# Gate and up of a chunk by seven block products for eight, with GpSimd forming the weight sums and one gate product

## The chip, the cores and the metric

The kernel runs on one core of a Trainium2 chip, as one program without loops on the host. Its time is the device time in microseconds from start to end of an execution, as the median of several. TensorE (PE) multiplies, VectorE (DVE), ScalarE (ACT) and GpSimd (POOL) work on data in SBUF; GpSimd does not read PSUM here; SyncE (SP) issues the loads.

## The reference, cut to what matters

Two layers of a trunk. In each, a SwiGLU feed-forward network (FFN), a token mixer and a second FFN work on 768 tokens (256 of context, 512 latent) of width 1024. The change touches the FFNs alone.

```python
def swiglu(h, wg, wu, wd):
    return (jax.nn.silu(h @ wg) * (h @ wu)) @ wd

def ffn_sub(h, m, sub, j, p):
    y = swiglu(sandwich_in(h, m, sub, p), p['w_gate'][j], p['w_up'][j], p['w_down'][j])
    return sandwich_out(h, y, m, sub, p, 0.5)
```

D_MODEL is 1024, D_FF 2752 = 21.5 chunks of 128. In the last layer the second FFN computes only the 512 latent tokens.

## The kernel before

Everything is kept transposed: features on the 128 partitions, tokens on the free axis, in two halves of 384 tokens (256 in the last FFN). Products have float32 accuracy out of three matmuls in fp32r: every operand is split in a high half (rounded to fp32r) and a low half (the rest), and `three` adds high x high, high x low and low x high. The normed input is `hn` (high and low, 8 blocks of 128 features), the weights come as tiles of 1024 columns: SP loads one into one of four `raw` slots, ScalarE copies the high half into `wsp` (`w_hi`, L892), VectorE subtracts to get the low half (`w_lo`, L1334; in the tails GpSimd, L784, by `split_by_pool`). `wsp` holds two tiles; a tile is converted two tiles ahead of its use, and its high half waits until TensorE is done with the tile whose place it takes.

An FFN runs over chunks of 128 columns of D_FF in three groups, `GROUPS = [(0, 6), (6, 8), (14, 8)]`. The first two chunks are made in the head, beside the norm of the input. The others: for each chunk a gate tile, then an up tile, each against both token halves, 8 blocks of features by 3 matmuls: a unit of 24 matmuls into one PSUM bank (banks 0 and 1 for gate, 2 and 3 for up). `silu_done` frees a gate bank, `amul_done` an up bank. ScalarE takes Silu of the gate out of PSUM into `sg2` (L999), VectorE multiplies it with up into `af2` (L1509), ScalarE copies the high half to `aT` (L1004), VectorE subtracts the low half (L1513). The last half chunk shares one tile between gate and up. After the up stretch of a group comes its down stretch: 8 tiles of `w_down`, each against both token halves with as many blocks as the group has chunks, summed by VectorE in `yF` (L1458, L1461). The last group's down stretch is two passes of 8 single units, one per token half, and beside the second (the tail) run the norms: squares on ScalarE (L914), their sums on GpSimd (L775), and post and pre norm on VectorE (L1415, L1422, L1441, L1446).

Every engine has its own program in the order that is written out by hand, and they meet at counting semaphores. Also on VectorE, in the order of `mod_plan`, stands the modulation: `silu(c) @ w_mod` as 32 units of 4 pieces; a piece is four operations over 512 columns (`mod_tiles`, L1356 and L1359), a unit ends with 8 transposes on TensorE (`mod_turn`, L1951) and two reductions (`mod_reduce`, L1366). GpSimd has nothing to do between the head of an FFN and its tail.

The FFNs are (l, j): layer l, first or second. By the trace the up stretches begin at 44, 1096, 1664 and 2641 us.

## Time and profile before

| what | value |
|---|---|
| median of 3 runs | 3056.74 us (3053.74 to 3060.01) |
| span of the profiled execution | 3053.8 us |
| its own device time | not measured apart from the span; the median above is 2.9 us over the span |
| TensorE busy | 2912.8 us, 95% |
| VectorE, ScalarE, GpSimd busy | 1639.7, 1017.2, 329.7 us |
| mean granted clock of TensorE | 0.979 of 2.4 GHz |

A row of instructions gives the line of the kernel, engine, operation, tile written <- tiles read, shapes and count. Matmuls are pipelined, so the mean duration of one (325 ns) is longer than the distance to the next. The same holds in part for VectorE: the next operation starts before the record of the last one has ended.

### The profile page before, as it was taken

The page shows a single profiled execution, that of the slowest core. Times are in us where ns is not written, and L with a number is a line of the kernel's source. Part 1 is how long each engine was busy: PE and PEld are TensorE (multiplying, and loading weights), DVE is VectorE, ACT ScalarE, POOL GpSimd, SP SyncE. Part 2 cuts the span into 40 slices and gives each one's busy share as a digit, 9 for nine tenths or more (in the row PEclk, how much of TensorE's full clock was granted, in tenths as well). Part 3 has the DMA queues.
Part 4 walks back from the last instruction along what each step waited for, and adds up shares of the span by engine and source line. Part 5 has one row for each costly group of instructions (what it writes and reads, how often), then busy time and mean ns, then how long its engine had stood idle before and what let it go on. Part 6 is the DMA issues. An engine that isn't in the chain of part 4 may idle for free. (4 is left out here: it accounts for less than half of the span.)

```text
span 3053.8 us, 48883 instructions
## 1 busy us (share of the span) xinstructions
PE 2912.8 (95%) x17780; PEld 2769.2 (91%) x17780; DVE 1639.7 (54%) x2869; ACT 1017.2 (33%) x1714; POOL 329.7 (11%) x323
## 2 busy tenths in 40 slices
PE   6999999999998899999999999999999998899997
PEld 6999999979876889999999899999988876899997
DVE  4576565666346563465336676545566446643334
ACT  4212112444436352221224312212353545532233
POOL 2000000320003150000005000000150002500002
PEclk8999999999999999999999999999999999999999
DMA  6444444332200232344324344424432200433333
GB/s 230 126 130 124 117 126 136 111 87 63 70 8 32 61 95 59 97 124 116 83 63 121 106 125 125 123 73 134 117 107 63 85 14 26 131 96 98 93 94 111
DMA packets 457428, 297.61 MB, mean 97 GB/s; under 512 B 35342, under 2 KB 412532, under 8 KB 457276
## 3 DMA queue, kind: packets, MB, share of 16 engines
q1 hardware_dynamic: 454352, 288.92, 32.7%
q10 hardware_dynamic: 2924, 6.70, 0.6%
q8 instruction: 91, 1.49, 0.2%
q14 instruction: 61, 0.50, 0.1%
HBM read 293.23 MB, written 2.32 MB: 97 GB/s over the span
## 5 line engine op out<-in xcount | busy, mean ns | idle before, releaser
L1889 PE MATMUL ps<-hn,wsp 128*128 128x384 f32 (+1 forms) x3136 | 1029.7, 328 | 33.5 <-DVE hn L1422 20.2
L1890 PE MATMUL ps<-hn,wsp 128*128 128x384 f32 (+1 forms) x3136 | 1020.9, 326 | 0.0
L1891 PE MATMUL ps<-hn,wsp 128*128 128x384 f32 (+1 forms) x3136 | 1020.5, 325 | 0.0
L1334 DVE TENSOR_TENSOR wsp<-raw,wsp 128x1024 fp32r<-128x1024 f32 x364 | 451.5, 1240 | 459.8 <-ACT wsp L892 459.7
L1889 PEld LDWEIGHTS ps<-hn,wsp 128*128 128x128 f32 x3136 | 596.7, 190 | 47.8 <-issue 21.6
L1890 PEld LDWEIGHTS ps<-hn,wsp 128*128 128x128 f32 x3136 | 597.5, 191 | 0.0
L1891 PEld LDWEIGHTS ps<-hn,wsp 128*128 128x128 f32 x3136 | 597.1, 190 | 0.0
L892 ACT ACTIVATE wsp<-raw 128x1024 fp32r<-128x1024 f32 x404 | 425.1, 1052 | 486.3 <-PE ps L1891 458.1
L1889 PE MATMUL ps<-aT,wsp 128*128 128x384 f32 (+1 forms) x1344 | 439.3, 327 | 15.2 <-DVE wsp L1334 11.2
L1890 PE MATMUL ps<-aT,wsp 128*128 128x384 f32 (+1 forms) x1344 | 434.9, 324 | 0.0
L1891 PE MATMUL ps<-aT,wsp 128*128 128x384 f32 (+1 forms) x1344 | 434.6, 323 | 0.0
L775 POOL TENSOR_TENSOR scr<-scr 128x384 f32<-128x384 f32 (+1 forms) x168 | 175.0, 1045 | 2014.2 <-ACT scr L914 2003.8
L1359 DVE SCALAR_TENSOR_TENSOR macc<-modw,silc,macc 128x512 f32<-128x512 f32 x448 | 303.5, 744 | 0.0
L1889 PEld LDWEIGHTS ps<-aT,wsp 128*128 128x128 f32 x1344 | 254.3, 189 | 20.2 <-issue 13.7
L1890 PEld LDWEIGHTS ps<-aT,wsp 128*128 128x128 f32 x1344 | 254.3, 189 | 0.0
L1891 PEld LDWEIGHTS ps<-aT,wsp 128*128 128x128 f32 x1344 | 254.1, 189 | 0.0
L1004 ACT ACTIVATE aT<-scr 128x384 f32 (+5 forms) x160 | 79.7, 498 | 508.3 <-DVE scr L1509 508.3
L1509 DVE TENSOR_TENSOR scr<-ps,scr 128x384 f32<-128x384 f32 (+3 forms) x176 | 92.2, 524 | 252.7 <-PE ps L1891 247.7
L999 ACT ACTIVATE scr<-ps 128x384 f32<-128x384 f32 (+3 forms) x160 | 74.5, 466 | 427.6 <-PE ps L1891 427.6
L1513 DVE TENSOR_TENSOR aT<-scr,aT 128x384 f32 (+5 forms) x176 | 92.4, 525 | 140.9 <-ACT aT L1004 131.8
L784 POOL TENSOR_TENSOR wsp<-raw,wsp 128x1024 fp32r<-128x1024 f32 x38 | 90.9, 2392 | 83.3 <-ACT wsp L892 82.9
L1461 DVE TENSOR_TENSOR yF<-ps,yF 128x384 f32 (+1 forms) x64 | 33.6, 524 | 114.5 <-PE ps L1891 114.5
(231 smaller groups left out, 2968.9 us busy)
## 6 DMA issues: line engine op xcount, KB each, us to landing
modw<-in_w_mod SPq DMA_DIRECT2D x144, 512.0 KB, 4.2
raw<-in_ffn_w_gate SPq DMA_DIRECT2D x188, 256.0 KB, 3.5
raw<-in_ffn_w_up SPq DMA_DIRECT2D x188, 256.0 KB, 4.1
raw<-in_ffn_w_down SPq DMA_DIRECT2D x64, 448.0 KB, 3.4
raw<-in_w_in SPq DMA_DIRECT2D x96, 256.0 KB, 3.0
raw<-in_ffn_w_down SPq DMA_DIRECT2D x64, 256.0 KB, 4.1
raw<-in_w_out SPq DMA_DIRECT2D x64, 256.0 KB, 3.1
raw<-in_ffn_w_down SPq DMA_DIRECT2D x64, 192.0 KB, 3.6
```

What stands on the lines that cost most here:

```text
L775: pool.tensor_tensor(acc[post][:, 0:w], acc[post][:, 0:w], sq2[i % NSQ][:, 0:w], ALU.add).then_inc(acc_done, 1)
L784: pool.tensor_tensor(wsp[:, cs, 1, 0:width], raw[:, slot, 0:width], wsp[:, cs, 0, 0:width].bitcast(F32), ALU.subtract).then_inc(wlo_done, 1)
L892: act.activation(wsp[:, cs, 0, 0:width], raw[:, slot, 0:width], ACT.Copy).then_inc(whi_done, 1)
L999: act.activation(sg2[n][lo:P, 0:w], ps[0:P - lo, n, 0:w], ACT.Silu).then_inc(silu_done, 1)
L1004: act.activation(aT[lo:P, 0, kc, a:a + w], af2[n][lo:P, 0:w], ACT.Copy).then_inc(ahi_done, 1)
L1334: dve.tensor_tensor(wsp[:, cs, 1, 0:width], raw[:, slot, 0:width], wsp[:, cs, 0, 0:width].bitcast(F32), ALU.subtract).then_inc(wlo_done, 1)
L1359: ins = dve.scalar_tensor_tensor(out=macc[:, v], in0=w, scalar=silc[:, v, k:k + 1], in1=macc[:, v], op0=ALU.mult, op1=ALU.add)
L1509: dve.tensor_tensor(af2[b][lo:P, 0:w], ps[lo:P, bank, 0:w], sg2[b][lo:P, 0:w], ALU.mult).then_inc(amul_done, 1)
L1513: dve.tensor_tensor(low, af2[b][lo:P, 0:w], aT[lo:P, 0, kc, a:a + w].bitcast(F32), ALU.subtract).then_inc(alo_done, 1)
L1889: pe.matmul(dst, w(0), x(0), start=first, stop=False)
L1890: pe.matmul(dst, w(0), x(1), start=False, stop=False)
L1891: return pe.matmul(dst, w(1), x(0), start=False, stop=last)
```

## The change

An FFN has four groups, `[(0, 5), (4, 5), (9, 5), (14, 7)]`. The first group takes the half chunk in and is computed as before; in the very first FFN the next two groups as well. All other groups (58 chunks in all) compute gate and up of a chunk by seven products of 12 matmuls in place of eight: the blocks are gate and up against the two halves of the features, and the two halves of the features against the two token halves.

- GpSimd: `sums_of_inputs` makes four sums of input blocks once per FFN (40 operations of a token half's width, the results are split by ScalarE and VectorE into `tA`, `tD` and the place of the late half of `hn`); `sums_of_weights` makes four sums of 512 columns per chunk, one in place in `raw`, and the product of Silu and up for the late token half.
- ScalarE: high halves of seven operands of 512 columns per chunk, the first product copied out of PSUM to `p1`, Silu from SBUF.
- VectorE: low halves of the seven operands, seven sums of products (`comb_done` counts them), the early product, two low halves of the activation.
- TensorE: 84 matmuls for 96, in four operand places of 512 columns (`operand_slot`) and banks 0 to 3; a product waits for the sum that frees its bank.
- The residual stream `xT` gives its place to `tD`: ScalarE's queue writes it to HBM (`spill`) at the start of an FFN and reads it back after the last up stretch.
- The modulation pieces stand at other steps (`MOD_AT`). All loops of the FFNs and last passes are written out. A raw tile's place is free when all seven operands of its chunk are split.

```diff
-GROUPS = [(0, 6), (6, 8), (14, 8)]
-GMAX = 8
+GROUPS = [(0, 5), (4, 5), (9, 5), (14, 7)]
+UP_TILES = [5, 10, 10, 14]
+SLOTS, OWN_SLOTS = 7, 5
+QUARTERS = 7
+def classical_groups(l, j): return 3 if (l, j) == (0, 0) else 1
...
+def operand_slot(G, m):
+    return (m + min(m // QUARTERS, 1 if G == 5 else 3)) % 4
...
+MOD_AT = {
+    (0, 0): {(0, UP): [2, 2, 0], (0, DOWN): [1] * KD, (1, UP): [2, 2, 4, 2, 2], (1, DOWN): [1] * KD,
+             (2, UP): [2, 2, 4, 2, 2], (2, DOWN): [1] * KD, (3, UP): [1, 1, 1, 1, 0, 0, 0]},
+    (0, 1): {(0, DOWN): [1] * KD, (1, UP): [1, 1, 1, 1, 0], (1, DOWN): [1] * KD, (2, UP): [1, 1, 1, 1, 0],
+             (2, DOWN): [1] * KD, (3, UP): [1, 1, 1, 1, 0, 0, 0]},
+}
+MOD_AT[1, 0] = MOD_AT[0, 1]
...
+        spill = nc.dram_tensor("spill", (P, KD, T), F32).ap()
+        tD = overlay("tD", [P, 2, 2, KD // 2, HW], F32R)
...
+            def sums_of_inputs(l, j):
...
+                def put(k, dst, a, b, op, of):
+                    if of:
+                        pool.wait_ge(tsum_done, base + 4 * (of - 1) + k + 1)
+                    pool.tensor_tensor(dst[:, k, 0:w], a, b, op).then_inc(tsum_done, 1)
+                pool.wait_ge(hlo_done, KD * (pre_event(l, 2 * j, 1) + 1))
+                f1, f2, f4 = tF[:, 0], tF[:, 1], tF[:, 2]
+                for k in range(h):
+                    put(k, f1, late(0, k), low(0, k), ALU.subtract, 0)
...
+                def second_product(i):
+                    pool.wait_ge(silu_done, q0 + 2 * i + 4)
+                    pool.tensor_tensor(af2[1][:, 0:w], af2[1][:, 0:w], sg2[1][:, 0:w], ALU.mult).then_inc(amul_done, 1)
+                for i in range(G):
+                    tg, tu = t0 + 2 * i, t0 + 2 * i + 1
+                    gate, up = raw[:, tg % RAW], raw[:, tu % RAW]
+                    if i == 0:
+                        pool.wait_ge(tlo_done, 4 * (2 * l + j + 1))
+                        pool.wait_ge(wlo_done, splits_before(t0 - 2) + RAW)
+                    pool.wait_ge(raw_in[tg % RAW], 32 * (tg // RAW + 1))
+                    pool.wait_ge(raw_in[tu % RAW], 32 * (tu // RAW + 1))
+                    if i > 0:
+                        pool.wait_ge(wlo_done, e0 + QUARTERS * (i - 1) + 4 + RAW)
+                    pool.tensor_tensor(wsum[:, 0], up[:, 0:W], up[:, W:2 * W], ALU.add).then_inc(wsum_done, 1)
+                    pool.wait_ge(wsum_done, s0 + 4 * i + 1)
+                    pool.tensor_tensor(wsum[:, 1], wsum[:, 0], gate[:, 0:W], ALU.subtract).then_inc(wsum_done, 1)
+                    pool.tensor_tensor(up[:, 0:W], gate[:, 0:W], up[:, 0:W], ALU.subtract).then_inc(wsum_done, 1)
+                    pool.wait_ge(wsum_done, s0 + 4 * i + 2)
+                    if i > 0:
+                        pool.wait_ge(wlo_done, e0 + QUARTERS * (i - 1) + 7 + RAW)
+                    pool.tensor_tensor(wsum[:, 2], gate[:, W:2 * W], wsum[:, 1], ALU.subtract).then_inc(wsum_done, 1)
+                    if i > 0:
+                        second_product(i - 1)
+                second_product(G - 1)
...
+            def operand_hi(t0, G, m):
+                i, q = m // QUARTERS, m % QUARTERS
+                tg, tu = t0 + 2 * i, t0 + 2 * i + 1
+                z, W = operand_slot(G, m), KD // 2 * P
+                gate, up = raw[:, tg % RAW], raw[:, tu % RAW]
+                src = (gate[:, 0:W], wsum[:, 1], up[:, 0:W], wsum[:, 0], gate[:, W:2 * W], up[:, W:2 * W], wsum[:, 2])[q]
+                act.wait_ge(raw_in[tg % RAW], 32 * (tg // RAW + 1))
+                act.wait_ge(raw_in[tu % RAW], 32 * (tu // RAW + 1))
+                if q in (1, 2, 3, 6):
+                    act.wait_ge(wsum_done, seven_sums(t0) + 4 * i + {3: 1, 1: 2, 2: 3, 6: 4}[q])
+                act.wait_ge(unit_done, operand_free(t0, G, m))
...
+                def seven(t0, G, i, g):
...
+                    act.wait_ge(unit_done, u0 + 1)
+                    if c > 0:
+                        act.wait_ge(comb_done, 7 * c - 2)
+                    act.activation(p1[:, 0:w], ps[:, 0, 0:w], ACT.Copy).then_inc(part_out, 1)
+                    ahead(m0 + 4)
+                    ahead(m0 + 5)
+                    ahead(m0 + 6)
+                    ahead(m0 + 7)
+                    act.wait_ge(comb_done, 7 * c + 5)
+                    act.activation(sg2[0][:, 0:w], sg2[0][:, 0:w], ACT.Silu).then_inc(silu_done, 1)
+                    ahead(m0 + 8)
+                    ahead(m0 + 9)
+                    if g == len(GROUPS) - 1 and i == OWN_SLOTS:
+                        act.wait_ge(mod_sum, mods_after(l, j))
+                    act.wait_ge(amul_done, q + 3)
+                    act.activation(aT[:, i, 0, a0:a0 + w], af2[0][:, 0:w], ACT.Copy).then_inc(ahi_done, 1)
+                    act.wait_ge(comb_done, 7 * c + 7)
+                    act.activation(sg2[1][:, 0:w], sg2[1][:, 0:w], ACT.Silu).then_inc(silu_done, 1)
+                    ahead(m0 + 10)
+                    act.wait_ge(amul_done, q + 4)
+                    act.activation(aT[:, i, 0, a1:a1 + w], af2[1][:, 0:w], ACT.Copy).then_inc(ahi_done, 1)
...
+                def seven(t0, G, i, g):
...
+                    low(m0 + 4)
+                    dve.wait_ge(part_out, c + 1)
+                    dve.wait_ge(unit_done, u0 + 2)
+                    dve.tensor_tensor(p16[:, 0:w], ps[:, 1, 0:w], p1[:, 0:w], ALU.add).then_inc(comb_done, 1)
+                    low(m0 + 5)
+                    dve.wait_ge(unit_done, u0 + 3)
+                    dve.wait_ge(comb_done, 7 * c + 1)
+                    dve.tensor_tensor(p167[:, 0:w], ps[:, 2, 0:w], p16[:, 0:w], ALU.add).then_inc(comb_done, 1)
+                    low(m0 + 6)
+                    dve.wait_ge(unit_done, u0 + 4)
+                    dve.tensor_tensor(p16[:, 0:w], ps[:, 3, 0:w], p16[:, 0:w], ALU.add).then_inc(comb_done, 1)
+                    dve.wait_ge(comb_done, 7 * c + 2)
+                    dve.wait_ge(ahi_done, q)
+                    dve.tensor_tensor(af2[1][:, 0:w], ps[:, 3, 0:w], p167[:, 0:w], ALU.add).then_inc(comb_done, 1)
+                    low(m0 + 7)
+                    dve.wait_ge(unit_done, u0 + 5)
+                    dve.wait_ge(amul_done, q + 2)
+                    dve.tensor_tensor(sg2[0][:, 0:w], ps[:, 0, 0:w], p1[:, 0:w], ALU.add).then_inc(comb_done, 1)
+                    reduce_last()
+                    mods(g, UP, i)
+                    low(m0 + 8)
+                    dve.wait_ge(unit_done, u0 + 6)
+                    dve.tensor_tensor(af2[0][:, 0:w], ps[:, 2, 0:w], p167[:, 0:w], ALU.add).then_inc(comb_done, 1)
+                    low(m0 + 9)
+                    dve.wait_ge(silu_done, q + 3)
+                    dve.wait_ge(comb_done, 7 * c + 6)
+                    dve.tensor_tensor(af2[0][:, 0:w], af2[0][:, 0:w], sg2[0][:, 0:w], ALU.mult).then_inc(amul_done, 1)
+                    dve.wait_ge(unit_done, u0 + 7)
+                    dve.tensor_tensor(sg2[1][:, 0:w], ps[:, 3, 0:w], p16[:, 0:w], ALU.add).then_inc(comb_done, 1)
+                    low(m0 + 10)
+                    dve.wait_ge(ahi_done, q + 1)
+                    dve.tensor_tensor(aT[:, i, 1, a0:a0 + w], af2[0][:, 0:w], aT[:, i, 0, a0:a0 + w].bitcast(F32),
+                                      ALU.subtract).then_inc(alo_done, 1)
+                    dve.wait_ge(ahi_done, q + 2)
+                    dve.tensor_tensor(aT[:, i, 1, a1:a1 + w], af2[1][:, 0:w], aT[:, i, 0, a1:a1 + w].bitcast(F32),
+                                      ALU.subtract).then_inc(alo_done, 1)
...
+                def seven(t0, G, i, g):
...
+                    if i == 0:
+                        pe.wait_ge(amul_done, q + 2)
+                        pe.wait_ge(tlo_done, 4 * (2 * l + j + 1))
+                    else:
+                        pe.wait_ge(comb_done, 7 * c - 2)
+                    product(t0, G, m0, 0, lambda p, k: hn[:, p, k, a0:a0 + w])
+                    product(t0, G, m0 + 1, 1, lambda p, k: tD[:, 0, p, k, 0:w])
+                    if i > 0:
+                        pe.wait_ge(comb_done, 7 * c - 1)
+                    product(t0, G, m0 + 2, 2, lambda p, k: hn[:, p, k, a1:a1 + w])
+                    if i > 0:
+                        pe.wait_ge(comb_done, 7 * c)
+                    product(t0, G, m0 + 3, 3, lambda p, k: tA[:, p, k, 0:w])
+                    turn_last()
+                    pe.wait_ge(part_out, c + 1)
+                    product(t0, G, m0 + 4, 0, lambda p, k: hn[:, p, K + k, a0:a0 + w])
+                    pe.wait_ge(comb_done, 7 * c + 2)
+                    product(t0, G, m0 + 5, 2, lambda p, k: tD[:, 1, p, k, 0:w])
+                    pe.wait_ge(comb_done, 7 * c + 4)
+                    product(t0, G, m0 + 6, 3, lambda p, k: hn[:, p, K + k, a1:a1 + w])
```

## Rows read from the trace of the kernel before

**Rows 1.** The page's busy times and shares by engine.
```profile
PE 2912.8 (95%) x17780; PEld 2769.2 (91%) x17780; DVE 1639.7 (54%) x2869; ACT 1017.2 (33%) x1714; POOL 329.7 (11%) x323
```

**Rows 2.** TensorE's waits: total us, times, longest.
```profile
PE ps L1889 <- DVE wsp L1334: 24.1, 16, 4.7
```

**Rows 3.** Windows over up and down stretches; the last one of the second FFN.
```profile
core 0: us, PE busy (x) PEld busy (x) DVE busy (x) ACT busy (x) POOL busy (x), PEclk, DMA share, GB/s
1465.40:1590.20 124.80, 124.80 (x722) 124.80 (x721) 35.32 (x46) 28.44 (x44) 0.00 (x0) 1.00 0.23 63
2760.20:2851.00 90.80, 90.80 (x770) 90.80 (x769) 32.78 (x47) 27.73 (x47) 0.00 (x0) 1.00 0.34 97
1397.00:1464.70 67.70, 67.70 (x397) 67.63 (x396) 41.47 (x61) 8.91 (x9) 0.00 (x0) 1.00 0.44 124
1128.70:1184.00 55.30, 53.43 (x309) 53.14 (x308) 18.56 (x24) 16.59 (x26) 0.00 (x0) 1.00 0.25 72
```

**Rows 4.** VectorE's operations by shape, whole span: busy us, mean ns, idle.
```profile
L1513 DVE TENSOR_TENSOR aT<-scr,aT 128x384 f32 x108 | 60.3, 559 | 94.8 <-ACT aT L1004 94.8
L1513 DVE TENSOR_TENSOR aT<-scr,aT 128x256 f32 x36 | 15.3, 426 | 28.0 <-ACT aT L1004 28.0
```

**Rows 5.** VectorE in order of time: start, us, operation.
```profile
165.81 0.56 DVE L1458 COPY yF<-ps 128x384 f32 x1 [0.92 <-PE ps L1891]
166.29 2.73 DVE L1359 SCALAR_TENSOR_TENSOR macc<-modw,silc,macc 128x512 f32<-128x512 f32 x4
...
262.42 1.23 DVE L1334 TENSOR_TENSOR wsp<-raw,wsp 128x1024 fp32r<-128x1024 f32 x1 [0.24 <-ACT wsp L892]
263.56 2.73 DVE L1359 SCALAR_TENSOR_TENSOR macc<-modw,silc,macc 128x512 f32<-128x512 f32 x4
```

**Rows 6.** ScalarE's operations by shape, whole span.
```profile
L892 ACT ACTIVATE wsp<-raw 128x1024 fp32r<-128x1024 f32 x404 | 425.1, 1052 | 486.3 <-PE ps L1891 458.1 <-PE ps L1962 26.9 <-DMA raw<-in_ffn_w_up 0.6
L1004 ACT ACTIVATE aT<-scr 128x384 f32 x108 | 56.7, 525 | 388.0 <-DVE scr L1509 388.0
L1004 ACT ACTIVATE aT<-scr 128x256 f32 x36 | 15.0, 418 | 83.0 <-DVE scr L1509 83.0
```

**Rows 7.** GpSimd's operations by shape, whole span.
```profile
L784 POOL TENSOR_TENSOR wsp<-raw,wsp 128x1024 fp32r<-128x1024 f32 x38 | 90.9, 2392 | 83.3 <-ACT wsp L892 82.9
L775 POOL TENSOR_TENSOR scr<-scr 128x256 f32<-128x256 f32 x42 | 34.7, 830 | 390.5 <-ACT scr L914 388.5
L850 POOL TENSOR_TENSOR otok<-otok,hh 128x512 f32<-128x512 f32 x3 | 3.8, 1274 | 12.6 <-DVE hh L1827 12.6
```

**Rows 8.** VectorE and GpSimd in order of time, where they overlap.
```profile
39.51 0.17 DVE L1383 TENSOR_TENSOR colt<-modT,vecA 128x16 f32<-128x16 f32 x1
39.72 0.92 DVE L1385 SCALAR_TENSOR_TENSOR gcol<-colt,vecA 128x16 f32<-128x16 f32 x1
39.61 0.99 POOL L775 TENSOR_TENSOR scr<-scr 128x384 f32<-128x384 f32 x1 [2.86 <-ACT scr L914]
...
1109.05 1.01 DVE L1441 TENSOR_TENSOR ps<-yM,ps 128x384 f32<-128x384 f32 x2
1112.65 1.93 DVE L1334 TENSOR_TENSOR wsp<-raw,wsp 128x1024 fp32r<-128x1024 f32 x1 [1.54 <-ACT wsp L892]
1112.48 1.02 POOL L775 TENSOR_TENSOR scr<-scr 128x384 f32<-128x384 f32 x1
1113.64 1.79 POOL L775 TENSOR_TENSOR scr<-scr 128x384 f32<-128x384 f32 x1
```

**Rows 9.** TensorE in order of time, last down pass of (0, 1).
```profile
1601.62 0.68 PE L1889 MATMUL ps<-aT,wsp 128*128 128x384 f32 x1 [1.94 <-DVE wsp L1334]
1602.10 0.52 PE L1890 MATMUL ps<-aT,wsp 128*128 128x384 f32 x1
1602.42 0.52 PE L1891 MATMUL ps<-aT,wsp 128*128 128x384 f32 x1
...
1604.98 0.36 PE L1890 MATMUL ps<-aT,wsp 128*128 128x384 f32 x1
```

More of the change, by code:

```diff
@@ L691, in ffn @@
-                        t0 += KD
-                assert t0 == ffn_tile0(l, j) + FFN_TILES
+                        for s in range(KD):
+                            down(down_tile0(l, j, g) + KD * n + s, g, s)
+                            load_mods(l, j, g, DOWN, s)
             def mixer(l):
@@ new lines, in chunk @@
+                def chunk(t, q, k, half=False):
+                    lo = OVER if half else 0
+                    for n, (a, w) in enumerate(hv):
+                        act.wait_ge(unit_done, units_before(t) + n + 1)
+                        act.wait_ge(amul_done, q + n + 1)
+                        act.activation(sg2[n][lo:P, 0:w], ps[0:P - lo, n, 0:w], ACT.Silu).then_inc(silu_done, 1)
+                    next_hi(t, down_width(t + 2))
+                    for n, (a, w) in enumerate(hv):
+                        act.wait_ge(amul_done, q + n + 3)
+                        act.activation(aT[lo:P, k, 0, a:a + w], af2[n][lo:P, 0:w], ACT.Copy).then_inc(ahi_done, 1)
+                    if not half:
+                        next_hi(t + 1, down_width(t + 3))
@@ L1571, in ffn @@
-                    t0 += KD
+                    t0 = down_tile0(l, j, g)
+                    for s in range(KD):
+                        d = d0 + 2 * s
+                        unit = units_before(t0 + s) + 1
+                        down_evac(unit, s, hv, 0, None if g == 0 else d - DOWN_OUT + 3)
+                        reduce_last()
+                        mods(g, DOWN, s)
+                        down_evac(unit + 1, s, hv, 1, None if g == 0 else d - DOWN_OUT + 4)
+                        if s == 0 and g == classical_groups(l, j) - 1:
+                            input_lo(hn[:, 1, 0:KD // 2, late], hn[:, 0, 0:KD // 2, late], tS, w, 4)
+                        ahead(t0 + s)
@@ L1988, in last_pass @@
                 q = ffn_pair0(l, sub // 2) + 2 * NCH
[L1989 to L1991 removed]
+                for dt in range(KD):
+                    last_output(l, sub, 0, dt, dt, active(q, GROUPS[-1][1], 0) if dt == 0 else None)
                 pe.wait_ge(alo_done, q + 2)
@@ new lines, in mods, with turn_last, chunk @@
+                def mods(g, phase, step):
+                    to_turn.extend(u for u, q in mod_pieces(l, j, g, phase, step) if q == 3)
+                def turn_last():
+                    while to_turn:
+                        mod_turn(to_turn.pop())
+                def chunk(t, q, first, half):
+                    for wi, freed in ((0, silu_done), (1, amul_done))[:1 if half else 2]:
+                        pe.wait_ge(wlo_done, splits_before(t + wi) + 1 + RAW)
+                        for n, (a, w) in enumerate(hv):
+                            pe.wait_ge(freed, q + 1 + max(n, first))
+                            output(2 * wi + n, (t + wi) % 2, KD, a, w, normal)
@@ new lines, in ffn @@
+                for g, (c0, G) in enumerate(GROUPS):
+                    t0 = up_tile0(l, j, g)
+                    if g < classical_groups(l, j):
+                        for i in range(3 if g == 0 else G):
+                            chunk(t0 + 2 * i, pairs_before(l, j, g) + 2 * i + (4 if g == 0 else 0),
+                                  1 if g == 0 else 0, g == 0 and i == 2)
+                            mods(g, UP, i)
+                            turn_last()
+                    else:
+                        for i in range(G):
+                            seven(t0, G, i, g)
+                            mods(g, UP, i)
```

553 lines of the change are left out of this document (335 added, 218 removed).

## The prediction, made before the change was run

> **What bounds the kernel now.** I read the page's shares first, then who TensorE waits for, then windows over the feed-forward networks (FFNs), then single operations on the other engines. TensorE is busy 95% of the span, VectorE 54%, ScalarE 33%, GpSimd 11% [rows 1]. Its longest wait in total is 24.1 us, for VectorE's low halves of weights [rows 2]. In the gate and up stretches it never stops: 720 matmuls of 384 columns in 124.80 us, 0.1733 us each, and 768 of 256 columns in 90.80 us, 0.1182 us each, at the full granted clock, which is the 2.4 GHz level [rows 3]. The reader is to see that one matmul less there is 0.17 or 0.12 us less, as long as the other engines keep up, and that GpSimd is idle in all of these stretches. A chunk (128 columns of gate and of up, both token halves) is 96 matmuls now: 16.64 us at 384 columns, 11.35 at 256.
>
> **What is removed.** Four matrix blocks on either side give eight products of 12 matmuls; the change makes seven. That is 12 matmuls less in 58 chunks: 7 in the first FFN (its last group alone), 17 in each of the others. 41 chunks have 384 columns (12 x 0.1733 = 2.08 us each, 85.3), 17 have 256 (1.42 each, 24.1): 109.4 us, if TensorE stays at its pace of 14.56 and 9.93 us a chunk.
>
> **What is added on VectorE.** Back to back it issues faster than the durations say: a 384-column operation is followed after 0.48 us, four 512-column modulation steps take 2.73 us (0.66 each), a 1024-column split is followed after 1.14 [rows 5]. The line through 384 and 1024 gives 0.61 for 512 columns, and 256 columns are 0.13 below 384, as in the durations [rows 4]: 0.35. A chunk had two splits of 1024 and four operations of 384: 4.2 us. It gets seven splits of 512 (4.27), seven sums of products out of PSUM, one product and two low halves of the activation (ten by 0.48): 9.07 us, or 7.8 at 256 columns. Alone that is under TensorE's 14.56 and 9.93, and so it is with a modulation piece (2.7 us, and a reduction on every fourth, 0.3 on average).
>
> **What is added on GpSimd, and the port.** Per chunk: four sums of weights of 512 columns, 1.27 us each by the row of that shape, and one product of 384 (1.0) or 256 columns (0.83, waits in it); 6.1 us [rows 7, 8]. This is the part that decides. A split on VectorE that started 0.17 us into a GpSimd operation took 1.93 us in place of 1.23; the GpSimd operation that came into that split took 1.79 in place of 1.02; a VectorE operation with both inputs in SBUF and 16 columns took 0.92 beside GpSimd, where its like took 0.17; and VectorE operations with one input in PSUM run at 0.5 us each beside GpSimd, undisturbed [rows 8]. So the two take turns whenever both read SBUF with two inputs. On VectorE these are the seven splits, the product, the two low halves and the modulation steps, not the seven sums. The 1.93 also says for how long: 0.70 of the 0.85 us that GpSimd's record still had. So a weight sum keeps the port 1.27 - 0.15 = 1.12 us. The Trainium skill (SBUF — State Buffer, Who interferes with whom) has the same rule, that a VectorE instruction with two SBUF inputs contends with a GpSimd instruction that reads SBUF, but lets the loser wait for the whole instruction. By its letter each of five turns is 0.15 us dearer; that is a rival below.
>
> **A middle chunk, step by step.** I follow VectorE from its seventh sum to the next one.
> Own issue: 9.07. Behind the seventh sum it must wait for ScalarE's Silu, then for ScalarE's next high half (0.63 for 512 columns, between the rows of 384 and 1024 [rows 6]), while GpSimd's product holds the port: 1.5 us. Behind the fifth sum it waits for Silu and the high half of the eighth operand: 1.2. Then the weight sums: each starts while VectorE sums from PSUM or idles, and holds the next split. If GpSimd gets the port whenever it waits: 1.12, 1.12, 0.65, 0.28; if VectorE does: 1.12, 0.65, 0.65, 0.26. So 2.7 to 3.2. Sum 14.45 to 14.95 us. With a modulation piece, which fills the 1.2: 16.2 to 16.7. At 256 columns: 7.8 + 1.1 + 1.1 + 3.2 to 3.6 = 13.2 to 13.6; I take 13.4. Which engine gets the port no row shows, so I take the middle: 14.7, 16.45.
> So with a piece the change gives 0.2 us of its 2.1, and at 256 columns it costs 2.0 us a chunk. Queued behind VectorE's held splits are its sums, which free the PSUM banks of the products, and TensorE waits for both.
> The first chunk of a group starts with VectorE free and the last has no weight sums to make for the next: TensorE's own 14.56 (256 columns: 10.6 and 9.9). TensorE's queue takes about 1.2 us of lag per group at 384 columns, none at 256.
> 384 columns, four groups of 5: 14.6 + 3 x 16.45 + 14.6 - 1.2 = 77.4 for 83.2; three of 7: 14.6 + 3 x 16.45 + 2 x 14.7 + 14.6 - 1.2 = 106.8 for 116.5. Gain 23 + 29 = 52 us.
> 256 columns: two groups of 5: 10.6 + 3 x 13.4 + 9.9 = 60.7 for 56.8; one of 7: 87.5 for 79.5. Loss 16.
>
> **Input sums.** 40 GpSimd operations per FFN, 1.0 us each [rows 8], from the last normed input (in the second FFN at 1128.7) to the end of the first group's up stretch (its first loaded chunk begins at 1142.3, and 240 matmuls are 41.6 us: 1184), a window of 55.3 us [rows 3]. In it VectorE has about 16.7 us of two-input operations (nine splits by 1.14, ten low halves by 0.48, one conversion; an estimate from rows 5), which GpSimd must let pass: 56.7 of 56.8 us (1.5 of slack in the first down tile). It fits, with nothing to spare, behind TensorE's work; with that cover gone each us over is one lost. In the first FFN four modulation pieces more make it some 5 us late. The three conversions of the sums (ScalarE 1.3, VectorE 1.65 us each) fall on the first down tiles and cost about 3.
>
> **Edges and the rest.** Now a FFN loses about 5 us where up turns into the last down pass: a wait of 1.94 us, then the clock at its lower level (1.2 GHz, a matmul every 0.32 us) until 1604.98 [rows 9], and smaller ones. After, each of up to four edges waits for the last sum, split (0.74) and low half of the last chunk, about 3.3 us, against 2.1 us of matmuls that don't need them, and VectorE is late by then: 2 to 2.5 each. 9.5 for 5, in three FFNs, less in the first; with the 5 above +23 us in all (0 to 40). The tail passes have 21 matmuls a tile for 23, and are held by the norms in part: +4. One more group costs 16 sums out of PSUM on VectorE per FFN, with 5.2 us of TensorE per tile against 0.48 x 2 + 0.74 + 3.0 of VectorE: hidden, as in the 67.70 us stretch, where the work per tile is no smaller [rows 3]. The copy of the stream to HBM and back is 3.1 MB each way, issued from ScalarE's queue far ahead; the DMA engines are at 0.23 to 0.44 here: nothing.
>
> **Sum.** 3053.8 (the span of the profiled execution) - 52 + 16 + 23 + 4 = 3044.8; the median of the runs is 2.9 above that span, so 3048 us, 0.3% under before. The measurement tells 0.2% (6 us) from nothing.
>
> **Rivals.**
> TensorE keeps its pace. GpSimd's sums slip into VectorE's waits. For it: 9.07 and 6.1 fit into 14.56. Against: the turns in rows 8, and 15.2 + waits don't fit. 3056.7 - 109.4 + 27 = 2974. Chance 0.13.
> The clock falls in every middle round. TensorE idles 1.9 us in a round with a piece and 3.4 at 256 columns, and 1.94 was enough to lose 1.55 us [rows 9]. 38 middle rounds: up to 59 us, in part hidden since VectorE is behind: 3048 + 33 = 3081, at most 3107. Slower. It decides when the idle time comes in one piece. Chance 0.17.
> The input sums are late. If the chain needs more than 57 us, the down pass waits: 5 us over in three FFNs and 10 in the first, 3073. Chance 0.12.
> The port is held for the whole instruction: 5 x 0.15 x 38 = 28 us, 3076. Chance 0.08. (By the skill's rule.)
> The forecast's case, 0.50: with 0.5 us either way in the middle rounds and the bounds of the edges, 3015 to 3085; 0.30 of it faster, 0.12 same, 0.08 slower.
> Together: faster 0.43, same 0.15, slower 0.42. The range goes from 3000 to 3100 and leaves out most of the first rival and the top of the second.
>
> **What would show it.** Splits of 512 columns with a mean well over 0.70 us in the seven-product stretches and weight sums over 1.27: the turns. TensorE waiting for VectorE's splits, with middle rounds of 16.2 to 16.7 us with a piece, about 14.7 without, 13.4 at 256 columns. Granted clock under 1 there: the second rival. GpSimd's last input sum after the first group's up stretch: the third. Splits at 0.70 and rounds of 14.6 and 9.9 would prove me wrong; so would a weight sum that starves, as then high halves come late, which I have priced at nothing.

## The result and the profile after

The changed kernel takes 3136.84 us (median of 4 runs, 3135.58 to 3138.21), the kernel before 3056.99: a ratio of 1.0266, 95% interval [1.0249, 1.0284]. I had forecast 3048, within 3000 to 3100. The change is 2.7% slower, and the prediction was wrong in sign and outside its range. The profiled execution has a span of 3133.8 us; the terms of my sum gave 3044.8, so 89 us have to be found.

The page's busy times after the change, against [rows 1]:

```profile
PE 2867.8 (92%) x17084; PEld 2696.5 (86%) x17084; DVE 2131.0 (68%) x3619; ACT 1167.8 (37%) x2110; POOL 901.3 (29%) x773
```

The work is as planned: 696 matmuls fewer, VectorE up by 491 us, GpSimd by 572. TensorE is busy 45 us less, and the span is 80 us longer: TensorE waits more. For whom, in the view of [rows 2] (waits: us in total, times, longest):

```profile
PE ps L2248 <- DVE macc L1585: 52.7, 10, 7.6
PE ps L2186 <- DVE wsp L1554: 51.8, 39, 1.8
```

Two waits stand out. The second, for splits of operands, is the one I forecast: 39 short waits. The first I had not thought of: ten waits of up to 7.6 us in front of the transposes of the modulation accumulator (L2248). In the kernel before, the same wait was this:

```profile
PE ps L1951 <- DVE macc L1359: 2.3, 6, 0.4
```

**A middle round with a piece.** VectorE in order of time, group 1 of FFN (0, 1), from a seventh sum (L1831) to the next; after it GpSimd in the same stretch:

```profile
1293.61 0.54 DVE L1831 TENSOR_TENSOR scr<-ps,scr 128x384 f32<-128x384 f32 x1
1295.27 1.09 DVE L1554 TENSOR_TENSOR wsp<-wsum,wsp 128x512 fp32r<-128x512 f32 x1 [1.11 <-ACT wsp L1039]
1296.28 0.54 DVE L1834 TENSOR_TENSOR aT<-scr,aT 128x384 fp32r<-128x384 f32 x1
1296.74 1.65 DVE L1837 TENSOR_TENSOR aT<-scr,aT 128x384 fp32r<-128x384 f32 x1
1298.32 1.77 DVE L1554 TENSOR_TENSOR wsp<-raw,wsp 128x512 fp32r<-128x512 f32 x1
1300.01 0.55 DVE L1806 TENSOR_TENSOR scr<-ps,scr 128x384 f32<-128x384 f32 x1
1300.47 1.30 DVE L1554 TENSOR_TENSOR wsp<-raw,wsp 128x512 fp32r<-128x512 f32 x1
...
1303.70 1.15 DVE L1554 TENSOR_TENSOR wsp<-raw,wsp 128x512 fp32r<-128x512 f32 x1
...
1310.02 0.54 DVE L1831 TENSOR_TENSOR scr<-ps,scr 128x384 f32<-128x384 f32 x1
```

```profile
1294.79 1.01 POOL L892 TENSOR_TENSOR scr<-scr 128x384 f32<-128x384 f32 x1 [6.91 <-ACT scr L1198]
1296.52 1.46 POOL L904 TENSOR_TENSOR wsum<-raw 128x512 f32<-128x512 f32 x1 [0.72 <-DVE wsp L1554]
1298.06 1.48 POOL L906 TENSOR_TENSOR wsum<-wsum,raw 128x512 f32<-128x512 f32 x1
1299.50 1.73 POOL L907 TENSOR_TENSOR raw<-raw 128x512 f32<-128x512 f32 x1
1302.99 1.31 POOL L911 TENSOR_TENSOR wsum<-raw,wsum 128x512 f32<-128x512 f32 x1 [1.76 <-DVE wsp L1554]
```

The round is 1310.02 - 1293.61 = 16.41 us; I had 16.45. Five VectorE operations with both inputs in SBUF take 1.09, 1.65, 1.77, 1.30 and 1.15 us for 0.67 (a split) or 0.55 (a low half), each beside one of the five GpSimd operations, while the sums out of PSUM stay at 0.55. Each held one runs out its own 0.55 or 0.67 us counted from 0.11 to 0.14 us before the end of GpSimd's record. The four weight sums cost VectorE 1.10 + 1.10 + 0.63 + 0.48 = 3.3 us; I had 2.7 to 3.2. By the starts of the same line, rounds without a piece are 14.97 us (forecast 14.7) and those of 256 columns 13.5 (13.4). All 38 middle rounds are within 0.3 us of the forecast. The Trainium skill (SBUF — State Buffer, Who interferes with whom) calls the port pair that the two engines share an exclusive lock, and says of VectorE's two-port modes that whoever issues first has it for the whole instruction; the prediction applied that to these two-input operations. Here VectorE was let in 0.11 to 0.14 us before the end of GpSimd's record, so the measurement decides for the shorter hold.

**A turn from a down stretch into a seven-product stretch.** The same FFN, about group 0's last down tiles: VectorE, then TensorE, ScalarE and SyncE's queue, each in order of time:

```profile
1248.53 1.25 DVE L1554 TENSOR_TENSOR wsp<-raw,wsp 128x512 fp32r<-128x512 f32 x1 [2.89 <-ACT wsp L1039]
1251.73 0.94 DVE L1554 TENSOR_TENSOR wsp<-wsum,wsp 128x512 fp32r<-128x512 f32 x1 [1.95 <-ACT wsp L1039]
...
1253.06 3.27 DVE L1585 SCALAR_TENSOR_TENSOR macc<-modw,silc,macc 128x512 f32<-128x512 f32 x4
```

```profile
1248.23 0.51 PE L2268 MATMUL ps<-aT,wsp 128*128 128x384 f32 x2
1256.39 1.97 PE L2248 MATMUL ps<-cst,macc 128*128 128x128 f32 x8 [7.64 <-DVE macc L1585]
1258.01 0.67 PE L2186 MATMUL ps<-hn,wsp 128*128 128x384 f32 x1
1258.47 0.52 PE L2187 MATMUL ps<-hn,wsp 128*128 128x384 f32 x1
```

```profile
1247.87 0.63 ACT L1039 ACTIVATE wsp<-raw 128x512 fp32r<-128x512 f32 x1 [6.66 <-DMA raw<-in_ffn_w_up]
1251.07 0.63 ACT L1039 ACTIVATE wsp<-wsum 128x512 fp32r<-128x512 f32 x1 [2.57 <-POOL wsum L906]
```

```profile
1240.31 0.37 SPq L695 DMA_DIRECT2D modw<-in_w_mod  x1
1240.73 1.02 SPq L684 DMA_DIRECT2D raw<-in_ffn_w_gate  x2
1241.79 1.05 SPq L684 DMA_DIRECT2D raw<-in_ffn_w_up  x2
```

Read it from the bottom. The up tile is issued at 1241.79 and is there at 1247.87. In program order VectorE comes to the next stretch's first two operands ahead of the last modulation piece. It idles 2.89 us for the first, whose raw tiles are late, and 1.95 for the second, which goes through GpSimd's sums and ScalarE. Only then does it do the piece, whose load was issued ahead of these tiles. TensorE, done with the down tiles by 1248.7, waits for the piece before it may transpose. From the last down matmul to the first product it takes 9.3 us. In the kernel before, a turn with its transposes took TensorE 0.63 us, and none of its turns more than 1.25. One of them:

```profile
1464.71:1465.34 0.63, 0.63 (x9) 0.63 (x7) 0.39 (x1) 0.59 (x1) 0.00 (x0) 1.00 0.00 0
```

There are seven of the new turns (one in the first FFN, three in each of the two middle ones), 7.8 to 9.3 us each, 59 us in all. Here are three of them, in windows; granted clock (PEclk) behind the engines:

```profile
444.24:453.39 9.15, 1.62 (x9) 1.63 (x9) 7.19 (x10) 1.78 (x3) 4.86 (x4) 0.72 0.29 74
1382.97:1391.59 8.62, 1.63 (x10) 1.63 (x9) 6.66 (x10) 1.78 (x3) 4.40 (x3) 0.73 0.39 93
...
2106.36:2114.12 7.76, 1.62 (x9) 1.61 (x9) 6.27 (x9) 1.78 (x3) 3.55 (x3) 0.77 0.36 86
```

**The clock at 256 columns.** Two middle rounds of the last FFN, in windows:

```profile
2807.00:2820.50 13.50, 11.31 (x80) 10.91 (x79) 11.49 (x19) 5.62 (x12) 6.36 (x5) 0.87 0.27 77
2820.50:2834.00 13.50, 11.47 (x92) 10.86 (x91) 11.49 (x18) 5.62 (x12) 6.39 (x5) 1.00 0.29 79
```

In the first one TensorE idled 0.40 and 1.78 us, and then had its lower level (1.2 GHz) from 2813.7 to 2817.1. This happens in ten of the eleven middle rounds of this FFN, and the mean granted clock of its last up stretch is 0.90. It costs next to nothing: rounds with and without it are both 13.5 us (13.6 at most), as VectorE sets them. In the 27 middle rounds at 384 columns the clock stays at its upper level.

**The first down stretch.** VectorE, then TensorE, at the first tiles of group 0:

```profile
1207.90 3.43 DVE L1777 TENSOR_TENSOR tD<-tF,tD 128x1536 fp32r<-128x1536 f32 x2
1211.36 0.56 DVE L1686 COPY yF<-ps 128x384 f32<-128x384 f32 x1
```

```profile
1206.19 0.62 PE L2268 MATMUL ps<-aT,wsp 128*128 128x384 f32 x2 [1.85 <-DVE aT L1740]
...
1212.07 0.41 PE L2186 MATMUL ps<-aT,wsp 128*128 128x384 f32 x1 [2.81 <-DVE yF L1686]
```

Two conversions of the input sums stand in front of the eviction that frees TensorE's bank: 2.81 us, after 1.85 for the half chunk.

My theory was then: the turns cost some 55 us, for want of a better order on VectorE; the weight sums cost VectorE more on GpSimd than they would on VectorE itself; the conversions cost a little. The rivals: the loads set the turns whatever the order; VectorE is the bound, so what is put on it is added.

### The profile page after: what moved, and what is told of

It reads as the page before. It is cut to its first block and busy times, and to the rows that moved or that the text cites. A ratio compares the mean times of both kernels' runs of the same rounds, so it can differ in the third digit from the quotient of the medians.

```text
span 3133.8 us, 45497 instructions
## 1 busy us (share of the span) xinstructions
PE 2867.8 (92%) x17084; PEld 2696.5 (86%) x17084; DVE 2131.0 (68%) x3619; ACT 1167.8 (37%) x2110; POOL 901.3 (29%) x773
## 5 line engine op out<-in xcount | busy, mean ns | idle before, releaser
L2186 PE MATMUL ps<-hn,wsp 128*128 128x384 f32 (+1 forms) x2208 | 745.2, 337 | 86.9 <-DVE wsp L1554 50.2
L2187 PE MATMUL ps<-hn,wsp 128*128 128x384 f32 (+1 forms) x2208 | 733.1, 332 | 0.0
L2188 PE MATMUL ps<-hn,wsp 128*128 128x384 f32 (+1 forms) x2208 | 732.2, 332 | 0.0
L2186 PEld LDWEIGHTS ps<-hn,wsp 128*128 128x128 f32 x2208 | 429.1, 194 | 112.5 <-issue 83.7
L1543 DVE TENSOR_TENSOR wsp<-raw,wsp 128x1024 fp32r<-128x1024 f32 (+2 forms) x280 | 321.2, 1147 | 296.1 <-ACT wsp L1025 294.5
L1025 ACT ACTIVATE wsp<-raw 128x1024 fp32r<-128x1024 f32 (+2 forms) x320 | 299.3, 935 | 443.8 <-PE ps L2188 215.3
L2187 PEld LDWEIGHTS ps<-hn,wsp 128*128 128x128 f32 x2208 | 430.3, 195 | 0.0
L2188 PEld LDWEIGHTS ps<-hn,wsp 128*128 128x128 f32 x2208 | 430.1, 195 | 0.0
L1554 DVE TENSOR_TENSOR wsp<-raw,wsp 128x512 fp32r<-128x512 f32 x232 | 254.7, 1098 | 69.8 <-ACT wsp L1039 68.7
L904 POOL TENSOR_TENSOR wsum<-raw 128x512 f32<-128x512 f32 x58 | 80.0, 1380 | 731.9 <-DMA raw<-in_ffn_w_up 661.0
L831 POOL TENSOR_TENSOR scr<-scr 128x384 f32<-128x384 f32 (+1 forms) x168 | 174.5, 1042 | 217.7 <-ACT scr L1061 207.2
L1039 ACT ACTIVATE wsp<-raw 128x512 fp32r<-128x512 f32 x232 | 140.2, 625 | 175.5 <-PE ps L2188 118.0
L1554 DVE TENSOR_TENSOR wsp<-wsum,wsp 128x512 fp32r<-128x512 f32 x174 | 139.2, 800 | 84.5 <-ACT wsp L1039 84.5
L892 POOL TENSOR_TENSOR scr<-scr 128x384 f32<-128x384 f32 (+1 forms) x58 | 54.2, 935 | 419.7 <-ACT scr L1198 419.7
L2186 PE MATMUL ps<-tD,wsp 128*128 128x384 f32 (+1 forms) x464 | 155.2, 334 | 0.3 <-DVE scr L1810 0.3
```

The source lines that it names most:

```text
L831: pool.tensor_tensor(acc[post][:, 0:w], acc[post][:, 0:w], sq2[i % NSQ][:, 0:w], ALU.add).then_inc(acc_done, 1)
L892: pool.tensor_tensor(af2[1][:, 0:w], af2[1][:, 0:w], sg2[1][:, 0:w], ALU.mult).then_inc(amul_done, 1)
L904: pool.tensor_tensor(wsum[:, 0], up[:, 0:W], up[:, W:2 * W], ALU.add).then_inc(wsum_done, 1)
L1025: act.activation(wsp[:, t % 2, 0, 0:width], raw[:, t % RAW, 0:width], ACT.Copy).then_inc(whi_done, 1)
L1039: act.activation(wsp[:, (t0 + z // 2) % 2, 0, z % 2 * W:(z % 2 + 1) * W], src, ACT.Copy).then_inc(whi_done, 1)
L1543: dve.tensor_tensor(wsp[:, t % 2, 1, 0:width], raw[:, t % RAW, 0:width], wsp[:, t % 2, 0, 0:width].bitcast(F32), ALU.subtract).then_inc(wl ...
```

## The experiments

The kernel before ran beside each batch: 3055.5 to 3056.4 us.

**e1_turn_later.** As the changed kernel, but TensorE does the transposes of the last unit after the fourth product of the next stretch.

```diff
                         mods(g, DOWN, s)
-                    turn_last()
+                    if g + 1 < classical_groups(l, j):
+                        turn_last()
```

> The changed kernel, but where a down stretch is followed by a seven-product stretch TensorE makes the eight modulation transposes behind the fourth product of the first chunk and not ahead of the first. Theory A (TensorE stands at the transposes, which wait for VectorE's last modulation piece, which stands behind the splits of the first operands): the first product starts about 7 us earlier at each of seven edges, but the third operand is split only behind that piece, so 4 to 5 us an edge are won, 3137 - 32 = 3105 us. Rival B (the first operands are late by themselves, the transposes only stand beside them): under 1 us an edge, 3130 us or more.

Measured 3105.75 us, 1.0164 [1.0147, 1.0181] times the kernel before: 31 less than the change. The idle time at the turns is gone (0.9 us or less), but each stretch behind is 3 to 5 us longer (85.4 for 80.8 us of 5 chunks): VectorE still has the piece to do, behind the late operands.

**e2_sums_without_reads.** The four weight sums are replaced by GpSimd operations of the same size that read nothing; the operands then don't hold the sums.

```diff
-                    pool.tensor_tensor(wsum[:, 0], up[:, 0:W], up[:, W:2 * W], ALU.add).then_inc(wsum_done, 1)
+                    pool.memset(wsum[:, 0], 0.5).then_inc(wsum_done, 1)
...
```

> The changed kernel with GpSimd's four weight sums per chunk replaced by fills of the same 512 columns with a constant: the same writes and semaphores, but nothing read from SBUF. It leaves the sums of the weights out of the computation. Theory P (the two-input operations of VectorE and GpSimd take turns at a port): VectorE's splits go back to 0.70 us, rounds from 16.4, 14.97 and 13.5 us to TensorE's own 14.6, 14.6 and about 10, that is -39 - 2 - 38 us, and a few us at the edges: about 3137 - 85 = 3052 us. Rival Q (the order of VectorE's and ScalarE's steps alone makes the rounds): splits as long as before, at most 15 us less, 3122 us or more.

Measured 3037.56 us, 0.9946 [0.9929, 0.9963]. GpSimd without reads beside VectorE (GpSimd, then VectorE, in order of time):

```profile
1280.39 0.53 POOL L904 MEMSET wsum<- 128x512 f32 x1 [0.69 <-DVE wsp L1554]
1280.98 0.53 POOL L906 MEMSET wsum<- 128x512 f32 x1
```

```profile
1280.64 0.55 DVE L1837 TENSOR_TENSOR aT<-scr,aT 128x384 fp32r<-128x384 f32 x1
1281.19 0.69 DVE L1554 TENSOR_TENSOR wsp<-raw,wsp 128x512 fp32r<-128x512 f32 x1
```

Nothing is held, and the middle rounds go to 13.2 to 14.6 us with a piece (TensorE catches up behind a slow first chunk) and 10.0 at 256 columns: TensorE's pace. The run is 99 us shorter than the changed kernel, and that is what the sums cost in all; a part of it is the shorter time of the operations (0.53 for 1.3 us and more), which this run doesn't separate from the port.

**e3_last_ffn_by_eight.** The last FFN (256 columns) by eight products.

```diff
-def classical_groups(l, j): return 3 if (l, j) == (0, 0) else 1
+def classical_groups(l, j): return {(0, 0): 3, (1, 1): 4}.get((l, j), 1)
```

> The changed kernel with the groups of the last FFN (256 columns) computed by eight products as before, everything else (groups, input sums, spill) as changed. If seven products cost at 256 columns what the rounds of 13.5 us show against 11.35 by eight: its up stretches go from 61.9, 61.8 and 88.9 us to 56.8, 56.8 and 79.5, and with the down edges 3137 - 22 = 3115 us. If a narrow token half is no worse for the change than a wide one, the time stays within 5 us of 3137.

Measured 3108.22 us, 1.0173 [1.0156, 1.019], 29 less. Its up stretches go from 61.9, 61.8 and 88.9 us to 57.0, 57.0 and 79.7, its down stretches from 30.7 to 28.6.

**e4_sums_on_vector.** The weight sums from GpSimd to VectorE, one ahead of each of four splits or sums of the round, the first chunk's ahead of its first split.

```diff
+                    weight_sum(t0, G, i + 1, 0)
                     low(m0 + 5)
...
+                    weight_sum(t0, G, i + 1, 3)
                     reduce_last()
```

> The changed kernel with the four weight sums of a chunk on VectorE in place of GpSimd, between its own splits (the fourth in the wait for Silu behind the fifth sum). Theory P: GpSimd's sum costs VectorE 0.65 to 1.12 us of waiting and VectorE's own costs 0.61 of issue, so rounds are not longer but shorter: with a modulation piece 16.4 to about 15.95, without 14.97 to 14.6, at 256 columns 13.5 to about 11.8; the edges cost about 5 us more; 3137 - 26 = 3111 us. Rival Q (VectorE is full with its own work, GpSimd relieves it): 2.4 us more in each of 38 middle rounds, 3137 + 90 = 3227 us.

Measured 3096.12 us, 1.0132 [1.0114, 1.0149], 41 less. A sum takes 0.68 us there and is followed after 0.60, and the splits are back at 0.68. The round with a piece, from one seventh sum to the next (VectorE in order of time):

```profile
1287.15 0.55 DVE L1849 TENSOR_TENSOR scr<-ps,scr 128x384 f32<-128x384 f32 x1
...
1291.92 0.68 DVE L1555 TENSOR_TENSOR wsum<-raw 128x512 f32<-128x512 f32 x1
1292.52 0.68 DVE L1536 TENSOR_TENSOR wsp<-raw,wsp 128x512 fp32r<-128x512 f32 x1
...
1302.78 0.54 DVE L1849 TENSOR_TENSOR scr<-ps,scr 128x384 f32<-128x384 f32 x1
```

15.63 us for 16.41: 3.3 us of holds out, 4 x 0.60 = 2.4 of own work in. At 256 columns it is 11.8 for 13.5. An engine with more work of its own was faster, since it was no longer held.

**e5_product_on_vector.** The gate product of the late half back on VectorE, the sums left on GpSimd.

```diff
...
+                    dve.tensor_tensor(af2[1][:, 0:w], af2[1][:, 0:w], sg2[1][:, 0:w], ALU.mult).then_inc(amul_done, 1)
                     dve.wait_ge(ahi_done, q + 1)
```

> The gate product of the late token half goes back from GpSimd to VectorE, the weight sums stay on GpSimd. Chain theory: the product stands in a chain (Silu, product, high half, low half) at whose end VectorE waits anyway; on VectorE it takes 0.48 us for 1.0, and GpSimd's queue gets shorter. Moving four weight sums of 512 columns took 0.77 us off a round with a piece; I expect 0.3 us off each of the 58 rounds: 3120 us. Load theory: VectorE sets the round, so each of its 0.48 us is added: 3165 us.

Measured 3178.17 us, 1.0395 [1.0379, 1.0411]: 41 more, worse than either theory. Nearly all middle rounds at 384 columns are 0.53 us longer (16.94 for 16.41). VectorE in one of them, in order of time:

```profile
1305.94 0.69 DVE L1547 TENSOR_TENSOR wsp<-wsum,wsp 128x512 fp32r<-128x512 f32 x1 [1.12 <-ACT wsp L1032]
1306.55 0.55 DVE L1828 TENSOR_TENSOR scr<-scr 128x384 f32<-128x384 f32 x1
1307.02 1.65 DVE L1830 TENSOR_TENSOR aT<-scr,aT 128x384 fp32r<-128x384 f32 x1
1308.59 1.65 DVE L1833 TENSOR_TENSOR aT<-scr,aT 128x384 fp32r<-128x384 f32 x1
```

The product (L1828) adds 0.47 us of VectorE's own. Its hold of 0.42 on the split in front is gone (0.69 for 1.09), but the weight sums now meet both low halves in place of one, and their holds grow from 3.3 to 3.8 us: 0.47 - 0.42 + 0.46 = 0.51. So the load theory's direction holds and not its sum: this part of the change, the product on GpSimd, does pay, but an operation that moves also shifts which VectorE operations GpSimd's other work meets. The up stretches together are 36 us longer (682.2 for 657.1 and 223.5 for 212.5 at 256 columns), 20 of it in 38 middle rounds by 0.53; a few rounds there took longer (up to 18.31), and why is open.

**e6_piece_before_operands.** On VectorE the last piece of a down stretch ahead of the first operands. Nothing else changes.

```diff
+                    seven_next = g + 1 >= classical_groups(l, j)
...
-                        reduce_last()
-                        mods(g, DOWN, s)
+                        if not (s == KD - 1 and seven_next):
+                            reduce_last()
+                            mods(g, DOWN, s)
                         down_evac(unit + 1, s, hv, 1, None if g == 0 else d - DOWN_OUT + 4)
+                        if s == KD - 2 and seven_next:
+                            reduce_last()
+                            mods(g, DOWN, KD - 1)
```

> On VectorE the last modulation piece of a down stretch comes ahead of the first two operands of the seven-product stretch that follows, not behind them (7 edges). Order theory: VectorE idles 2.9 and 1.9 us in front of these operands, whose raw tiles come late, and the piece that TensorE's transposes wait for stands behind them; done in the idle time, it leaves 1.5 to 2.5 us of the 7.8 to 9.3 of TensorE's idle time, and the stretch behind doesn't get longer: 7 x 6 = 42 us less, 3095 us. Load theory: the raw tiles set the edge, the piece only fills in; then it is worth no more than the later transposes were (e1_turn_later): 3106 us or above.

Measured 3083.78 us, 1.0094 [1.0078, 1.0109]: 53 less, more than the order theory asked. VectorE, then TensorE, at the turn of the figure above:

```profile
1238.83 2.74 DVE L1585 SCALAR_TENSOR_TENSOR macc<-modw,silc,macc 128x512 f32<-128x512 f32 x4
1241.60 1.65 DVE L1554 TENSOR_TENSOR wsp<-raw,wsp 128x512 fp32r<-128x512 f32 x1
1245.24 0.97 DVE L1554 TENSOR_TENSOR wsp<-wsum,wsp 128x512 fp32r<-128x512 f32 x1 [1.99 <-ACT wsp L1039]
```

```profile
1242.02 1.03 PE L2253 MATMUL ps<-cst,macc 128*128 128x128 f32 x8
1243.39 0.41 PE L2191 MATMUL ps<-hn,wsp 128*128 128x384 f32 x1 [0.34 <-DVE wsp L1554]
```

The piece fills the idle time, TensorE waits 0.34 us for 7.64, its granted clock stays at 1.00, and the stretch behind is no longer than in the changed kernel (80.4 us for 80.8). The seven turns take 0.6 to 1.2 us in place of 7.8 to 9.3. The up tile still lands some 1 us before the last down matmul ends, as in the changed kernel: the loads are no earlier against TensorE, so it was the order.

**e7_conversions_spread.** VectorE's second to fourth conversion of the input sums after down tiles 0, 2 and 4 (ScalarE's part of the last one after tile 2).

```diff
-                        if g == 0:
-                            input_lo(tD[:, 0, 1, :, 0:w], tD[:, 0, 0, :, 0:w], tF[:, 1], w, 2)
...
+                        if g == 0 and s == 0:
+                            input_lo(tD[:, 0, 1, :, 0:w], tD[:, 0, 0, :, 0:w], tF[:, 1], w, 2)
```

> The low halves of the last three input sums (1.75 us each on VectorE) are no longer one after the other before the first down tile of group 0, but after tiles 0, 2 and 4. Conversion theory: the two in a row are what TensorE's gap of 2.8 us in the first tiles of that down stretch, and the matmuls at 0.32 us behind it, come from: 4 us less in each of the three FFNs with 384 columns, 2 in the last: 3123 us. Backlog theory: VectorE is behind there anyway (half chunk, first tiles), the work only moves: 3137, 3 either way.

Measured 3129.67 us, 1.0244 [1.0228, 1.0259], 7 less: between the two. The first down stretch is 3 us shorter in three FFNs (43.9 for 46.6 us) and 2.4 in the last, 11 in all, but the turns behind it grew a little (9.8 for 9.3 us), and a down stretch of the last FFN by 1.5; some 4 us came back. The wait of 1.86 us for the half chunk stays.

**e9_all_and_last_by_eight.** e1, e3, e4, e6 and e7 together.

> Together: the four weight sums on VectorE, the transposes later, the piece before the operands, the conversions spread, the last FFN by eight products. Sum theory: the gains add, since they lie at different places: 3136.8 - 41 (sums) - 41 (edges, order and transposes as one) - 14 (conversions) - 3 (what eight products give the last FFN once the sums are on VectorE: its down tiles at pace) = 3038 us, 0.6% under the kernel before. Overlap theory: all of them relieve the same lag of VectorE, and the larger ones take the smaller ones in: 3060 us, no better than the kernel before.

Measured 3050.51 us, 0.9981 [0.9969, 0.9992]: halfway between the theories, and less than 0.2% under the kernel before. The seven turns were 1.9 to 3.4 us; VectorE now makes the first chunk's sums just there, and e10 tests whether that is the reason.

**e8_seven_in_last_ffn_too.** As e9, but seven products in the last FFN as well.

> As e9_all_and_last_by_eight, but with seven products in the last FFN as well. From the stages of the runs so far: its three up stretches take 55.8, 55.8 and 79.4 us with the sums on VectorE, for 57.0, 57.0 and 79.7 by eight (2.6 less); its down stretches 30.7, 30.7 and 48.1 for 28.6, 28.6 and 46.8 (5.6 more), and the edges 0.7 more. 3050.5 + 3.7 = 3054 us: what seven products save in the rounds goes at the turns into the down stretches. Rival: with VectorE relieved at the edges the 256-column rounds reach TensorE's 9.9 us; 3 x 5 rounds by 1.9 us: 3026 us.

Measured 3056.31 us, 1.0 [0.9991, 1.0009]. The stages came about as expected (55.8, 55.8 and 79.5 us up; 30.7, 32.2 and 48.1 down): at 256 columns the change gives nothing.

**e10_first_sums_on_gpsimd.** As e9, but the first chunk's sums on GpSimd, which has nothing else to do there, and the piece ahead of the operands at every turn, those of the first FFN into stretches by eight products too. The edit is shown against e9.

```diff
-                if seven and t + 2 == seven[0]:
-                    for n in range(4):
-                        weight_sum(*seven, 0, n)
...
-                    seven_next = g + 1 >= classical_groups(l, j)
+                    seven_next = True
```

> As e9_all_and_last_by_eight, but the weight sums of each stretch's first chunk stay on GpSimd, and the piece comes ahead of the next stretch's operands at the two turns of the first FFN into stretches by eight products too. In e9 TensorE still idled 1.9 to 3.4 us at the turns into seven-product stretches, in e6 (sums on GpSimd) 0.6 to 1.3; in the first FFN 4.2 and 2.3. Edge theory: 7 x 1.3 + 2 x 2.5 = 14 us less: 3036 us. Port theory: these sums, beside the last down tiles' splits and the first operands, hold VectorE up by as much as they relieve it: 3046 us or more.

Measured 3028.71 us, 0.9922 [0.9907, 0.9937]: 27 us less than the kernel before beside it (3055.54), the best version of this study. The seven turns go from 1.9 to 3.4 us to 1.6 or less, and the two others of the first FFN from 4.2 and 2.3 to 0.9 and 0.6. The stretch behind a turn and, in the second line, the turn itself, in windows:

```profile
1229.67:1309.09 79.42, 76.74 (x437) 74.59 (x438) 69.49 (x120) 30.21 (x58) 8.06 (x7) 1.00 0.32 93
...
1228.28:1229.67 1.39, 0.00 (x1) 0.03 (x1) 1.24 (x1) 0.00 (x0) 1.31 (x2) 1.00 1.10 307
```

VectorE is busy 69.5 of 79.4 us there, TensorE 76.7: 79.4 us for 5 chunks, 83.2 by eight products.

**e11_no_input_sums_last.** As e10, without the input sums of the last FFN, which no longer uses them.

> As e10_first_sums_on_gpsimd, and the last FFN, which has no seven-product stretch, doesn't make the sums of its inputs (40 operations on GpSimd, three conversions on ScalarE and VectorE each). They and the conversions cost its group 0 2 to 3 us of down stretch (29.0 for 26.6 at TensorE's pace) and perhaps 1 of up: 3033 us. If the down stretch waits for the half chunk and not for the conversions: 3036, as e10.

Measured 3035.11 us, 0.9933 [0.9917, 0.9949], no different from e10. The first down stretch of that FFN took 28.96 us in both: TensorE's only wait in it is 2.0 us for the half chunk (L1764), as the rival said.

## Why the prediction was wrong

**Right: the middle rounds, the one with a piece in part by luck.** The turns at the port and the size of a hold gave 16.45, 14.7 and 13.4 us; measured 16.41, 14.97 and 13.5. I had left open who wins the port and taken the middle. The case in which GpSimd gets it was the truth: the holds came to 3.3 us, and the rounds without a piece to its bound of 14.95. With a piece that bound was 16.7; it had 0.3 us for the reductions in it, and none of the 21 middle rounds with a piece holds a reduction, so 16.45 hit by two errors that cancel. That 256 columns lose was right too (e3).

**Wrong, the larger part: "Edges and the rest".** This step priced the turns from up to down and never the turns from down into a seven-product stretch, 59 us, against about 0.63 us each before: 59.3 - 7 x 0.63 = 55 of the 89 us. I had listed what stands in VectorE's queue in a round, but not at the turn: I followed the new operands' own chain (load, GpSimd's sums, ScalarE, VectorE) nowhere, and did not ask what is queued behind the waiting split and who waits for that. A modulation piece and TensorE's transposes are. The order alone is worth 53 us (e6), so the cause is shown.

**Wrong, the smaller part: the first chunk of a stretch, "starts with VectorE free ... TensorE's own 14.56".** To its seventh sum it takes 19.2 us (1258.01 to 1277.2); the last chunk takes 12.4. It has a piece on VectorE and the two reductions of a unit (1.28 us), which the middle rounds with a piece don't have, and in the changed kernel the lower clock at its start: matmuls 0.32 us apart until about 1260.7. The clock is the small part: in e6 the granted clock stays at 1.00 and the first chunk still takes 18.7 to 19.1. Nor is it the port: in e2, where GpSimd reads nothing for its sums, it takes 18.0 to 19.6, but there the rounds behind it catch up, and here VectorE sets them and they don't. What the piece and the reductions each cost no run shows. So the 384-column stretches were 80.6 to 81.0 and 111.0 to 111.5 us for my 77.4 and 106.8. Over all: 657.1 us for 4 x 77.4 + 3 x 106.8 = 630.0, 27 over, and 212.5 for 208.9 at 256 columns, 4 over. Against 682.3 us by eight products at TensorE's pace the gain in the up stretches at 384 columns was 25 us, not 52.

**About right in sum: the other edges.** The two items make 86 of the 89 us, which is closer than the account is. Group 0's down stretch loses 7.8 us against TensorE's pace (46.6 for 38.8; forecast 3 for the conversions and 2 to 2.5 for the edge), the other down stretches 2.7 (44.3 for 41.6; forecast 2 to 2.5), and the last down passes came out about 2.5 us each better than by their fewer matmuls where I had 1 worse; these about cancel. The down stretches of 44.3 us stay, within 0.2 us, in every version run here. Other terms cancel too: group 0's up stretches lost 9 us against the matmuls that they no longer have, and the first FFN's turns and stretches by eight products 8, against 15 us that the up stretches before ran above TensorE's pace (136.1 for 133.1 us, for one) and that my sum carried over. And the 23 us of this step can't be added up again as it stands: 9.5 for 5 in three FFNs, 5 and 3 for the conversions in each of four FFNs are already over 30.

**The rivals.** TensorE keeps its pace: false, except where the sums read nothing (e2). The clock falls in every middle round: false at 384 columns, where the granted clock of an up stretch is 0.98 and at its lower level only behind the turn; true in ten of eleven rounds at 256 columns, where it cost nothing, as VectorE sets the round. Input sums late: false, GpSimd's last one ends at about 1191, 11 us before the down stretch, and its next work waits for a load. Port for the whole instruction: false by 0.11 to 0.14 us a hold. So the measured time, 3137, lay beyond all of them, and the range did not hold it, because it was made of bounds on costs that I had seen; what was missing was not a size but a place.

## What to carry to other kernels

At every boundary between two loops, write out each in-order queue across it and ask of each instruction that must wait for a late load what stands behind it and who waits for that: here independent work behind a waiting split cost 53 us, and moving it cost nothing. When two engines share a port, count what moving work to the idle engine costs the busy one: four sums of 0.60 us of VectorE's own time cost it 3.3 us a round from GpSimd, while one product of 0.47 us cost it 0.42 from there. And look at what the rest of the idle engine's work meets once something has moved (e5). Then keep work of the first kind on GpSimd only where VectorE isn't the bound (e10), and keep an algorithm with fewer products only where its matmuls are long enough to cover its sums: at 256 columns it gave nothing in any version.
